# Four output tiles opened at once in the down projections, and the norm sums in other banks and places

**Trace summary.** How to read it: one execution, slowest core, us unless ns; L and a number is a source line. 1 busy time by engine, 2 the same in 40 slices (tenths; PEclk the granted TensorE clock), 3 DMA queues, 4 the chain that set the end, 5 groups by cost and what they waited for, 6 DMA issues and landing times.

```text
span 592.7 us, 11754 instructions; the slowest of 8 cores (585.8 to 592.7 us)
## 1 busy us (share of the span) xinstructions
PE 567.3 (96%) x4390; PEld 490.4 (83%) x4390; DVE 445.7 (75%) x960; ACT 371.5 (63%) x789; POOL 40.0 (7%) x79
## 2 busy tenths in 40 slices
PE   5999998999999998989999999999899999999995
PEld 3565577888888887969999999799897999999895
DVE  4753236887878865489999999973787779998994
ACT  6533144656656454669778886762673868888782
POOL 0240001221212210000000000001000000000000
PEclk9999999999999999979999999899989999999999
DMA  8492332342333436495666667794959989998921
GB/s 237 135 269 55 106 108 73 106 121 86 112 98 104 121 81 209 118 326 184 257 219 214 213 216 254 227 320 150 332 177 303 338 297 300 321 305 279 316 93 39
DMA packets 35112, 115.88 MB, mean 196 GB/s; under 512 B 4688, under 2 KB 5872, under 8 KB 34928
## 3 DMA queue, kind: packets, MB, share of 16 engines
q1 hardware_dynamic: 31168, 102.46, 53.6%
q0 software_dynamic: 3696, 12.52, 7.1%
q10 hardware_dynamic: 192, 0.15, 0.1%
HBM read 113.20 MB, written 1.92 MB: 194 GB/s over the span
## 4 chain that ended last, share of the span: by engine, by line
PE 76%; DVE 10%; ACT 6%; DMA 4%; issue 3%; DVEq 0%; ACTq 0%; SPq 0%
PE psum L454 10%; PE psum L1138 9%; PE psum L1129 8%; PE psum L854 7%; PE psum L1143 5%; PE psum L456 4%; PE psum L503 4%; PE psum L504 4%; PE psum L502 4%; PE psum L858 3%; PE psum L646 3%; PE psum L663 3%; PE psum L625 3%; DVE b_lo L297 3%; PE psum L1382 3%
## 5 line engine op out<-in xcount | busy, mean ns | idle before, releaser
L297 DVE TENSOR_TENSOR a_lo<-a_raw,a_hi 128x1024 bf16<-128x1024 f32 (+2 forms) x61 | 64.3, 1068 | 51.6 <-ACT a_hi L292 51.4
L292 ACT ACTIVATE a_hi<-a_raw 128x1024 fp32r<-128x1024 f32 (+2 forms) x61 | 56.1, 937 | 41.2 <-PE psum L504 31.4
L297 DVE TENSOR_TENSOR b_lo<-b_raw,b_hi 128x1024 bf16<-128x1024 f32 (+1 forms) x57 | 66.2, 1185 | 2.7 <-ACT b_hi L292 2.7
L454 PE MATMUL psum<-gx,a_hi 128*128 128x384 f32 (+1 forms) x384 | 65.1, 321 | 0.0
L454 PEld LDWEIGHTS psum<-gx,a_hi 128*128 128x128 f32 x384 | 58.9, 189 | 4.2 <-issue 3.3
L1205 ACT ACTIVATE conv_t<-psum,taps 128x194 f32<-128x194 f32 (+1 forms) x88 | 38.1, 483 | 32.2 <-DVE psum L1256 32.2
L292 ACT ACTIVATE b_hi<-b_raw 128x1024 fp32r<-128x1024 f32 (+1 forms) x57 | 57.0, 1031 | 2.0 <-DMA b_raw<-in_w_g 1.1
L1138 PE MATMUL psum<-h_hl,b_hi 128*128 128x392 f32 (+1 forms) x296 | 56.5, 332 | 0.0
L1266 DVE SCALAR_TENSOR_TENSOR conv_t<-psum,taps,conv_t 128x194 f32<-128x194 f32 (+1 forms) x176 | 55.8, 379 | 0.0
L502 PE MATMUL psum<-a_hi,gx 128*128 128x512 f32 x90 | 52.1, 579 | 0.0
L1138 PEld LDWEIGHTS psum<-h_hl,b_hi 128*128 128x128 f32 x296 | 46.7, 188 | 0.4 <-DVE conv_t L1266 0.2
(11 more groups left out here) (213 smaller groups left out, 1191.5 us busy)
## 6 DMA issues: line engine op xcount, KB each, us to landing
b_raw<-in_w_up SPq DMA_DIRECT2D x49, 512.0 KB, 6.8
a_raw<-in_w_up SPq DMA_DIRECT2D x24, 512.0 KB, 7.0
a_raw<-in_w_kq SPq DMA_DIRECT2D x16, 512.0 KB, 3.6
b_raw<-in_w_down SPq DMA_DIRECT2D x16, 512.0 KB, 5.7
extra_raw<-in_w_up SPq DMA_DIRECT2D x15, 512.0 KB, 5.6
b_raw<-in_w_g SPq DMA_DIRECT2D x13, 512.0 KB, 8.9
a_raw<-in_w_down SPq DMA_DIRECT2D x12, 512.0 KB, 6.0
a_raw<-in_w_v SPq DMA_DIRECT2D x16, 256.0 KB, 5.6
```

Of the source, the lines that this page charges most:

```text
L292: act.activation(w_hi[s][:, :width], w_raw[r][:, :width], ACT.Copy).then_inc(hi_made, 1)
L297: engine.tensor_tensor(w_lo[s][:, :width], w_raw[r][:, :width], w_hi[s][:, :width], ALU.subtract)\
L454: pe.matmul(out, weights(n, k)[0], gx[:, part, k, cols], start=part == 0 and k == 0, stop=False)
```

**Timings so far.**

| | before |
|---|---|
| time, median of 3 runs | 594.23 us (593.26 to 595.18) |
| the profiled execution: its own time | 594.47 us |
| its span on the slowest core (core 0) | 592.7 us |
| spans of the eight cores | 585.8 to 592.7 us |
| TensorE matmul busy | 567.3 us (96%) |
| TensorE weight loads busy | 490.4 us (83%) |
| VectorE busy | 445.7 us (75%) |
| ScalarE busy | 371.5 us (63%) |
| granted TensorE clock, mean of core 0 | 0.986 |

**Reference program.**

```python
def rms_norm(x, g):
    xf = x.astype(jnp.float32)
    y = xf * lax.rsqrt(jnp.mean(xf * xf, axis=-1, keepdims=True) + EPS)
    return (y * g.astype(jnp.float32)).astype(x.dtype)

def gmlp_proj(h, w_in, v_gain):
    z = jax.nn.gelu(h @ w_in, approximate=False)
    u, v = jnp.split(z, 2, axis=-1)
    return u, rms_norm(v, v_gain)

def conv_ffn(h, hist, w_up, conv_w, conv_b, w_down):
    a = h @ w_up
    T = a.shape[1]
    full = jnp.concatenate([hist.astype(a.dtype), a], axis=1)
    c = conv_b.astype(a.dtype)
    for j in range(CONV_W):
        c = c + full[:, j:j + T] * conv_w[j].astype(a.dtype)
    gate, val = jnp.split(c, 2, axis=-1)
    return (jax.nn.silu(gate) * val) @ w_down, full[:, -(CONV_W - 1):]
...
        xp = xp + op                                     # mixer: attention, then gMLP
        hp = rms_norm(xp, ln_ffn[i])
        fp, cp = conv_ffn(hp, zero_hist, f_w_up[i], f_conv_w[i], f_conv_b[i], f_w_down[i])
        xp = xp + fp
    y_prompt = rms_norm(xp, ln_final)
```

**Change tried.** Both down projections open four output tiles (parts 0 and 1 of d = 0 to 3) before part 2 of the first, over four PSUM banks (4 to 7) instead of three. The norm sums of `norm_v` go to bank 4 and those of `norm_y` to bank 3; `norm_y` issues its sums after the last output tile. For `norm_u`, VectorE gathers the squares after the first pair of tiles and before the next weight split, and TensorE asks for the result after unit k = 6 instead of k = 5.

```diff
@@ -65,7 +65,7 @@
 UNITS = U_DOWN1 + DOWN_UNITS
 DOWN_PARTS = [(0, 8), (8, 16), (16, FT)]
 
-DOWN_FIRST = 3
+DOWN_FIRST = 4
 DOWN_LEAD = 4
 DOWN_ORDER = [(d, part) for d in range(DOWN_FIRST) for part in range(2)] + [(d, 2) for d in range(DOWN_FIRST)] + [
     (d, part) for d in range(DOWN_FIRST, KT) for part in range(3)]
@@ -887,6 +887,7 @@
             self.hl, self.b, self.x_ready, self.late = hl, b, x_ready, late
 
         gather = 0
+        bank = NORM_BANK
 
         def squares(self, act, d):
             self.x_ready(act, d)
@@ -910,14 +911,14 @@
                     continue
                 if self.gather and d == self.gather:
                     pe.wait_ge(n_sum, self.at + d)
-                    pe.matmul(psum[:, NORM_BANK, :self.n], ones[:, :], gathered[:, :self.n], start=True, stop=False)
+                    pe.matmul(psum[:, self.bank, :self.n], ones[:, :], gathered[:, :self.n], start=True, stop=False)
                 pe.wait_ge(n_sq, self.at + d + 1)
-                pe.matmul(psum[:, NORM_BANK, :self.n], ones[:, :], sq[:, d % SQUARES, :self.n], start=d == 0,
+                pe.matmul(psum[:, self.bank, :self.n], ones[:, :], sq[:, d % SQUARES, :self.n], start=d == 0,
                           stop=d == KT - 1).then_inc(n_sum, 1)
 
         def sums_beside(self, pe, d):
 
-            if d >= 2:
+            if d >= 2 and self.bank == NORM_BANK:
                 self.sums(pe, [d - 2])
 
         def last_sums(self, pe):
@@ -925,7 +926,7 @@
 
         def root(self, act):
             act.wait_ge(n_sum, self.at + KT)
-            act.activation(rs[:, :self.n], psum[:, NORM_BANK, :self.n], ACT.Sqrt, scale=1.0 / D, bias=eps_col[:, :])\
+            act.activation(rs[:, :self.n], psum[:, self.bank, :self.n], ACT.Sqrt, scale=1.0 / D, bias=eps_col[:, :])\
                 .then_inc(n_root, 1)
 
         def parts(self, act):
@@ -1028,6 +1029,9 @@
             self.squares(act, d)
             act.activation(normed[:, d, :self.n], self.x[:, d, :], ACT.Copy, scale=gains[:, g:g + 1]).then_inc(y_gain, 1)
 
+        def last_sums(self, pe):
+            self.sums(pe)
+
         def act_after(self, act):
             self.squares(act, KT - 1)
             g = self.gain * KT + KT - 1
@@ -1053,7 +1057,7 @@
 
         def sums(self, pe):
             pe.wait_ge(own_gathered, 1)
-            pe.matmul(psum[:, NORM_BANK, :self.n], ones[:, :], gathered[:, :self.n], start=True, stop=True)\
+            pe.matmul(psum[:, self.bank, :self.n], ones[:, :], gathered[:, :self.n], start=True, stop=True)\
                 .then_inc(n_sum, KT)
 
     class ProjNorm(Norm):
@@ -1081,7 +1085,7 @@
     tails_out = sem("tails_out")
     UP = 2 * FT
     UP_BANKS = (0, 2, 4, 6)
-    DOWN_BANKS = (4, 5, 6)
+    DOWN_BANKS = (4, 5, 6, 7)
 
     own_made, own_spread = sem("own_made"), sem("own_spread")
     OWN_BESIDE = 4
@@ -1153,10 +1157,10 @@
                 self.up_pe(pe, i).then_inc(unit_used, 1)
             m = self.m
             for i, (d, part) in enumerate(DOWN_ORDER):
-                unit, bank = self.down0 + i, DOWN_BANKS[d % 3]
+                unit, bank = self.down0 + i, DOWN_BANKS[d % 4]
                 lo, hi = DOWN_PARTS[part]
-                if part == 0 and d >= 3:
-                    pe.wait_ge(down_out, KT * self.layer + d - 2)
+                if part == 0 and d >= 4:
+                    pe.wait_ge(down_out, KT * self.layer + d - 3)
                 if part == 0 and d in (0, 2):
                     free = self.at + FT - 3 + d // 2
                     pe.wait_ge(conv0, 2 * free)
@@ -1273,7 +1277,7 @@
             for d in range(KT):
                 splits.up_to(self.down0 + last_part(d) + DOWN_LEAD)
                 k = KT * self.layer + d + 1
-                add_out(dve, self.x[:, d, :], slice(2, n), DOWN_BANKS[d % 3], m, self.down0 + last_part(d), down_part,
+                add_out(dve, self.x[:, d, :], slice(2, n), DOWN_BANKS[d % 4], m, self.down0 + last_part(d), down_part,
                         down_out, k)
                 splits.up_to(ahead(self.down0 + last_part(d)))
                 norm_out.dve_beside(dve, d)
@@ -1335,13 +1339,13 @@
                                normed[:, k, :], start=k == 0 and side == 0, stop=k == KT - 1, skip_group_check=True)
             mm.then_inc(unit_used, 1)
             if k == 1:
-                norm_v.sums(pe, [KT - 2, KT - 1])
+                norm_v.sums(pe)
             if k == 4:
                 pe.wait_ge(n_rs, norm_v.nth + 1)
                 for i, (c0, rows) in enumerate(TOKENS):
                     mm = pe.transpose(psum[:rows, 6, P * i:P * (i + 1)], rs[:, c0:c0 + rows], ident[:, :])
                 mm.then_inc(rs_turned, 1)
-            if k == 5:
+            if k == 6:
                 norm_u.sums(pe)
         for d in range(KT):
             n = U_GU + d
@@ -1463,11 +1467,11 @@
         dve.tensor_scalar(x1[:, :, :2], x1[:, :, :2], own_shift[:, 6:7], None, ALU.mult).then_inc(own_moved, 1)
         splits.up_to(U_GU + 1)
         for i in range(4):
-            if i == 1:
-                norm_u.gather_all(dve)
             for d in (2 * i, 2 * i + 1):
                 norm_u.brief(dve, d)
                 norm_u.low(dve, d)
+            if i == 0:
+                norm_u.gather_all(dve)
             splits.up_to(U_GU + 2 + i)
             if i == 1:
                 dve.wait_ge(rs_turned, 1)
@@ -1531,6 +1535,7 @@
     late1 = LateNorm(3, 3, 1, x1, N1, 3, *late_parts(N1), go_ready)
     norm1 = Norm(3, 4, 1, x1, N1, 3, h1_hl, h1_b, go_ready, late1)
     norm_y = LastNorm(4, 0, 2, x1, N1, 4, None, None, lambda e, d: e.wait_ge(down_out, KT + d + 1))
+    norm_v.bank, norm_y.bank = 4, 3
     norm0.gather, norm_v.gather, norm_y.gather = 6, 7, 6
     ffn0 = Ffn(0, x0, N0, GAP0, norm0, U_UP0, U_DOWN0)
     ffn1 = Ffn(1, x1, N1, GAP1, norm1, U_UP1, U_DOWN1)
```

**Forecast.** TensorE is busy 96% of the span, so only its waits and slow-clock stretches count. Minus 0.4 us (gated unit), nothing (layer 0, norm sums), plus 0.3 us (layer 1): about minus 0.1 us, plus small other-core gain: 593.9 us, range 591.4 to 596.0.

**After the run.** About level: a run takes 0.21% more time than it did.

| | before | after |
|---|---|---|
| time, median | 594.35 us (21 runs) | 595.44 us (21 runs) |
| ratio after to before, 95% interval | | 1.0021 (1.0011 to 1.0030) |
| span of the slowest core in the profile | 592.7 us | 593.3 us |
| mean core span over undisturbed runs | 589.3 us (27 runs) | 590.7 us (19 runs) |
| mean granted clock over the same | 0.9942 | 0.9911 |

The changed kernel is slower by 0.21%, about 1.2 us. The two means come from different occasions, and before's own mean was 589.3 us on one chip and 588.9 us on another, so differences of some 0.4 us between such means tell nothing.

What follows compares the result with a forecast made beforehand.

Steps and rivals of the forecast that it cites:

- the wait for the gathered squares: Layer 1's gated unit: TensorE's 2.10 us wait for the sum of own squares goes, as the sum comes ahead of the split.
- VectorE's gapless run up to the copy ahead of the transposes: Layer 1's gated unit: the copy comes only 0.76 us sooner, so about 0.8 of some 3.8 us is kept.
- a fall of the clock may follow at the transposes: Layer 1's gated unit: a new clock fall at the waits ahead of the transposes may take back up to 1.3 us.
- the gated unit was put at minus 0.4 us: Layer 1's gated unit: moving the own squares was counted as minus 0.4 us in all.
- the eighth unit would start some 0.5 us later: Down projections: two wider units delay its start some 0.5 us; two more tiles done (0.27 us each layer 0, 0.19 layer 1).
- That cancels in layer 0: Layer 0's down projection: the some 0.5 us later start and two more tiles done, 0.27 us each, cancel.
- in layer 1 a wait of 0.83 us grows to some 2 us: Layer 1's down projection: this growth, a 0.3 us output-add wait gone and a possible clock fall, counted as plus 0.3 us.
- the sums of squares cost nothing in their other banks: Norm sums: the same matmuls at the same place in the chain ending the kernel; their bank costs nothing.
- The slower way that was named: Clock falls ahead of the transposes and in layer 1's down projection, 1.3 us each, little kept in return: 596.2 us.

**Why the prediction was wrong in its direction, and what cost the time.**

The main cause: opening four output tiles puts one wait of TensorE of 2.1 us (layer 0) and one of 2.4 us (layer 1) ahead of the eighth unit of the down projections, where there were waits of 0.4 and 0.6 us in layer 0 and of 0.3, 0.3 and 0.8 us in layer 1. Behind the long wait the granted clock falls to half on more of the cores, which costs each of them 1.2 to 1.8 us in that stage. With these two waits each filled with six matmuls of constants the kernel measured 0.9987 (0.9973 to 1.0001) of the kernel before, against 1.0021 (1.0011 to 1.0030) for the changed kernel without them; with the wait ahead of the transposes filled instead it measured 1.0023 (1.0010 to 1.0035).

The Trainium skill, "TensorE: Matmul & The Clock Gate", section "What's actually happening", says that the throttled clock is the default state and that activity releases it. By that rule matmuls of no use in a wait should pay where they keep the clock up, and the kernels with the down waits filled agree: no fall behind these two waits on any of 8 cores, against 7 falls in the changed kernel (5 in layer 0, 2 in layer 1).

Step by step:

- The forecast was no change, 593.9 us, with a slight gain; 595.44 us was measured, 0.21% slower beyond the interval, inside the range given.
- That the wait for the gathered squares (2.10 us on the slowest core) would go: right. It is gone from the waits of TensorE.
- That VectorE's gapless run up to the copy ahead of the transposes keeps most of this from counting, with 0.8 us kept and the rest turned into waits there: right on the core it was read from. There the copy came 0.81 us sooner, counted from the first v unit. On the other cores less was to be won, as their wait for the squares was mostly 1.8 us and not followed by a fall: with the own squares moved alone the stage took 40.0 us against 40.5 us on cores without a fall, and the kernel measured 0.9987 of before (0.9974 to 1.0000).
- That a fall of the clock may follow at the transposes: right, on 5 of 8 cores, with a granted clock of 0.63 over 4.6 us on core 0. It cost more than was counted: the gated unit was put at minus 0.4 us, and in the profiled executions it took 0.7 us more in the mean of the cores (41.4 against 40.7 us). These falls seem to hang on the ones before them. The five cores are those that had fallen in layer 0's down projection, and with only the down waits filled 1 of 8 cores fell here and the unit took 40.3 us, which is the minus 0.4 us of the forecast.
- That the eighth unit would start some 0.5 us later, paid by two more tiles done before: right. Counted from the first unit of the down projection it started 0.7 us later on core 0 in layer 0 (17.35 against 16.63 us), and on cores without a fall layer 0's down projection took 49.9 us against 49.7 us.
- "That cancels in layer 0" is the step that failed: a fall of the clock there was counted as nothing, and the stage took 0.8 us more in the mean of the cores (50.9 against 50.0 us). The sum balanced work and start, but not the clock. The prediction had read core 0, the slowest, where the clock had already fallen at this place before the change (0.52 from 374.7 to 377.6 us), so a fall stood on both sides of the sum. In the profiled execution of before only 2 of 8 cores had it; in that of the changed kernel 5 of 8, and 7 of 8 in the kernel with the transposes' wait filled, which has the same down projection. One wait of 2.1 us had taken the place of one of 0.4 and one of 0.6 us.
- That in layer 1 a wait of 0.83 us grows to some 2 us, with a gain and a possible fall that come to plus 0.3 us: the wait came at 2.41 us. The fall was priced at up to 1.3 us; it cost 1.6 to 1.8 us (115.7 us against 113.9 to 114.1 us) on 2 of 8 cores in the changed kernel, and 1.2 to 1.8 us on 6 of 8 in the kernel with the transposes' wait filled. Without a fall the stage gained 0.3 us, and in the mean of the cores it lost 0.1 us.
- That the sums of squares cost nothing in their other banks: nothing spoke against it. The wait ahead of the last of these matmuls is 0.5 us in both kernels. It was not tried alone, but the banks are as changed in both kernels with the down waits filled, and these are not slower than before.
- The slower way that was named, falls at the transposes and in layer 1, came true at both places and lacked the third, layer 0. Its time of 596.2 us stood just outside the prediction's own range (up to 596.0 us); the falls came on some cores only, and 595.44 us was measured.

Where the clock does not fall the balance is: 0.2 us lost in layer 0, 0.5 us won in the gated unit (40.0 against 40.5 us, read where the own squares were moved alone), 0.3 us won in layer 1, together 0.6 us won. That fits with the kernel that has all three long waits filled, which is below before (0.9985, 0.9971 to 0.9999). The change is a small gain in work and a larger loss in clock.

What stays open: on which cores and in which executions the clock falls, and why a fall in layer 0 was followed by one at the transposes. Two cores of one execution had waits of 2.13 and 2.16 us at the same unit, and one fell. The counts of falls are from one execution of each kernel. The down projections moved alone showed only three falls in their two stages in the profiled execution, though their mean clock over six runs (0.9923) was below before's (0.9942). And the two halves of the change, moved alone, add up to about no change (1.0011 and 0.9987), while together they cost 0.21%. The intervals are wide enough for chance, but the traces point at a second reading: around the transposes the clock fell on 0 of 8 cores with the down projections moved alone, on 3 of 8 with the own squares moved alone, and on 5 of 8 with both, all of them cores that had fallen in layer 0.

**What to carry to other kernels.**

Count TensorE's waits one by one and ask which of them a reordering makes longer: a sum that balances idle time against work misses the matmuls that run at half rate behind a long wait, here 1.5 us of them on each core where it happens. Read the clock on every core before you call a stage neutral, since the slowest core may be the one that had already paid. Look at the stages behind the changed one too, since here the fall in one stage was followed by one in the next. Where a long wait can't be avoided, a few matmuls of no use inside it are a cheap test of this, and here a gain (0.36% against the same kernel without them); removing the wait by making its data earlier works only if the next unit's data do not take its place.

**What the runs showed of the hardware.**

- Behind the longer waits more cores lost their clock, and no length made sure of it. In layer 0 the clock fell on 2 of 16 cores behind waits of 0.4 and 0.6 us (the kernel before, and the own squares moved alone) and on 14 of 24 behind one of 2.1 us (the three kernels with four tiles open and this wait left empty). In layer 1 it fell on 3 of 16 cores behind a wait of 0.84 us and on 9 of 24 behind one of 2.4 us. With the eighth unit split early it fell on 0 of 8 cores in layer 0 (waits of 0.33 and 0.97 us) and on 7 of 8 in layer 1 (2.19 us). With the waits filled it fell at 0 of 32 places. These are counts from one execution of each kernel. Two waits of 0.60 and 1.38 us with transposes between them led to a fall on one core, while another kept its clock across one of 2.16 us.
- A fall took the same amount of clock in every stage: 0.53 over 3.6 us at the transposes, 0.56 over 3.9 us in layer 1 and 0.63 over 4.6 us in the gated unit are each 1.7 us of full speed lost. The same page of the Trainium skill, section "Wait — 56ns, not 53.3ns?", puts the spacing of back-to-back matmuls at N / 1.2 GHz cold and at N / 2.4 GHz plus about 2.5 ns warm, which is nearly a ratio of two; the traces agree as far as they reach: a window that lies wholly in the low state shows a clock of 0.50 (layer 1, core 3 of the changed kernel).

```profile
562.00:564.60 2.60, 2.60 (x19) 0.50 0.73 208
```

- In time a fall costs 0.5 to 1.8 us, by the stage: 51.4 to 51.5 against 49.9 us in layer 0 (51.2 against 49.7 us in the kernel before), 115.3 to 115.7 against 113.9 to 114.1 us in layer 1. With the own squares moved alone, where layer 1 keeps its short waits, falls there cost less: 115.0 to 115.3 us against 114.2 to 114.5 us.
- About 1.5 us of matmuls in the wait, with 0.8 us of idle time left behind them, kept the clock at full rate on all eight cores in layer 0, in both kernels that have them; in layer 1 as much, with 1.0 us left, did the same.
